# Order and room of the first transfers in an eight-core transformer layer: conditioning slices, x and the first FFN weights

**Profiler page.** One profiled execution on the slowest core, in us unless ns is written; L12 is line 12 of the kernel. 1 busy time (PEld: TensorE's weight loads), 2 busy tenths in 40 slices (PEclk: granted clock), 3 DMA queues, 4 the chain that ended last, 5 costly groups with the idle time before them and its releaser, 6 DMA issues.

```text
span 2009.3 us, 35770 instructions; the slowest of 8 cores (1996.2 to 2009.3 us)
## 1 busy us (share of the span) xinstructions
PE 1827.6 (91%) x12580; PEld 963.4 (48%) x12580; DVE 1138.8 (57%) x2066; ACT 733.7 (37%) x1201; POOL 332.8 (17%) x418
## 2 busy tenths in 40 slices
PE   3379999999977999999999999969996999999998
PEld 0134444444436766766766654434342444444443
DVE  0265666666674555555555532586445766666666
ACT  4321111111174565655566668832317111111110
POOL 0000000000004444444355420340000000000000
PEclk9989999999988999999999999979997999999999
DMA  9730343333463113103103225129851111122105
GB/s 231 126 67 1 68 79 65 53 53 58 78 186 85 38 44 69 48 29 65 52 30 65 59 59 127 22 53 169 219 147 32 32 32 32 32 56 40 32 1 168
DMA packets 47518, 145.80 MB, mean 73 GB/s; under 512 B 5192, under 2 KB 6384, under 8 KB 40432
## 3 DMA queue, kind: packets, MB, share of 16 engines
q0 software_dynamic: 8928, 74.45, 21.2%
q1 hardware_dynamic: 38416, 69.05, 11.4%
HBM read 184.37 MB, written 33.56 MB: 108 GB/s over the span
## 4 chain that ended last, share of the span: by engine, by line
PE 81%; DMA 6%; ACT 4%; issue 3%; DVE 3%; SPq 1%; POOL 1%; DVEq 0%; ACTq 0%; POOLq 0%
PE psum L525 69%; PE psum L1054 6%; PE psum L1003 4%; DMA arena<-wblob 2%; SPq L180 1%; DMA xspill<-arena 1%; DMA arena<-zgate 1%; DMA arena<-xT 1%; POOL arena L1290 1%; PE psum L919 1%; DVE arena L659 1%; ACT arena L1016 1%; ACT arena L666 1%; PE psum L1101 0%; DVE arena L730 0%
## 5 line engine op out<-in xcount | busy, mean ns | idle before, releaser
L525 PE MATMUL psum<-arena 128*128 128x512 bf16 (+4 forms) x8868 | 1586.7, 337 | 152.7 <-DMA arena<-wblob 32.9
L525 PEld LDWEIGHTS psum<-arena 128*128 128x128 bf16 (+1 forms) x8868 | 776.4, 99 | 933.5 <-issue 244.7
L730 DVE SCALAR_TENSOR_TENSOR arena<-psum,arena 128x512 f32<-128x512 f32 x704 | 479.8, 743 | 3.6 <-PE psum L525 3.3
L706 ACT ACTIVATE arena<-psum 128x512 f32<-128x512 f32 x176 | 104.9, 597 | 775.3 <-PE psum L525 456.0
L1016 ACT ACTIVATE arena<-psum 128x1024 bf16<-128x1024 f32 (+1 forms) x288 | 273.2, 974 | 134.0 <-PE psum L1003 99.9
L709 DVE TENSOR_TENSOR arena<-arena,psum 128x512 bf16<-128x512 f32 x176 | 120.9, 688 | 337.1 <-PE psum L525 333.6
L180 POOL DMA_DIRECT2D arena<-wblob x62 | 33.8, 545 | 1129.6 <-PE psum L525 1121.9
L1054 PE MATMUL psum<-arena 128*128 128x129 bf16 x2176 | 169.9, 220 | 3.8 <-DVE arena L1073 2.3
L1054 PEld LDWEIGHTS psum<-arena 128*128 128x128 bf16 x2176 | 133.8, 97 | 39.4 <-issue 28.7
L1003 PE MATMUL psum<-arena 64*128 64x256 bf16 (+1 forms) x1152 | 105.5, 268 | 16.9 <-ACT arena L1086 8.2
L1029 DVE TENSOR_TENSOR arena<-arena 128x256 bf16<-128x256 bf16 (+1 forms) x184 | 74.8, 431 | 37.4 <-ACT arena L1016 28.8
(11 more groups left out here) (75 smaller groups left out, 746.3 us busy)
## 6 DMA issues: line engine op xcount, KB each, us to landing
arena<-wblob POOLq DMA_DIRECT2D x22, 1536.0 KB, 13.0
arena<-wblob POOLq DMA_DIRECT2D x32, 1024.0 KB, 10.9
zgate<-arena SPq DMA_DIRECT2D x64, 256.0 KB, 2.4
arena<-zgate SPq DMA_DIRECT2D x64, 256.0 KB, 14.3
arena<-xT SPq DMA_DIRECT2D x4, 2048.0 KB, 27.1
xspill<-arena SPq DMA_DIRECT2D x4, 2048.0 KB, 9.0
arena<-xspill SPq DMA_DIRECT2D x8, 1024.0 KB, 18.3
outT<-arena SPq DMA_DIRECT2D x32, 256.0 KB, 2.9
```

What stands on the lines that cost most here:

```text
L525: e.matmul(out_ap, l, r, start=s0, stop=s1),
L706: ta = B.op("act", lambda e, sap=sap, gb=gb: e.activation(sap[:], psum[:, gb, :], AF.Silu), deps=sdeps + [tg])
L730: tx = B.op("dve", lambda e, d=d, db=db, tsl=tsl: e.scalar_tensor_tensor(xT[:, d, tsl], psum[:, db, :], hg[:, d:d + 1], xT[:, d, tsl], ALU ...
```

**Starting point.**

- median of 3 runs: 2011.44 us (2010.51 to 2012.56)
- the profiled execution's own time: 2010.96 us
- its span, slowest core (all cores 1996.2 to 2009.3): 2009.3 us
- PE busy: 1827.6 us (91%)
- DVE, ACT, POOL busy: 57%, 37%, 17%
- chain that ended last, by engine: PE 81%, DMA 6%, ACT 4%
- DMA, arena<-wblob on that chain: 2% of the span
- clock granted to PE, mean over the cores: 0.974 to 0.977

**Reference program.**

```python
mod = (silu(c) @ w_ada + b_ada).reshape(b, 9, d)
sh0, sc0, g0, sh1, sc1, g1, sh2, sc2, g2 = [mod[:, j] for j in range(9)]
h = rmsnorm(x) * (1 + sc0) + sh0
x = x + 0.5 * g0 * ((silu(h @ w_ffn1_gate) * (h @ w_ffn1_up)) @ w_ffn1_down)   # d_ff = 2816
# then: attention and spatial gating from one projection, merged, added to x; then a second FFN
...
```

**Modification.** Slices 0 to 5 of the conditioning matrix get places of their own: four in the room of `hT` (the normalised x), two in the work area. They stand at the end of the blob, and the slot rotation starts with the weights of FFN groups 0 and 1 and slice 6. The transfers of the opening wait for one another: x tile 0 and slice 0 first; slice 1 behind x tile 0, slice 2 behind slice 0, slice 3 behind slice 1, group 0 behind slice 2, slice 4 behind group 0, x tile 1 behind slice 3, slice 5 behind x tile 1, x tile 2 behind slice 4, x tile 3 behind slice 5, group 1 behind x tile 2, slice 6 behind group 1. The norm of tile T is built just ahead of unit (0, T) in place of all four first; the write to `hT` waits for the matmuls of slices 0 to 3. The first unit of group 1 is built with the lookahead that the other units have, `hid` has 4 buffers for 2, the bias round trip (`tw`) waits for x tile 3, and the scheduler reckons with 310 bytes per ns for 230.

```diff
--- before.py
+++ after.py
@@ -226,7 +226,7 @@
             if t.sem is None:
                 t.end = s + c + (200.0 if e == "pe" else 100.0)
             else:
-                link[0] = max(link[0], s + 1500.0) + t.nbytes / 230.0
+                link[0] = max(link[0], s + 1500.0) + t.nbytes / 310.0
                 t.end = link[0] + 1000.0
             out.append(t)
             for u in t.users:
@@ -313,14 +313,9 @@
     return np.ascontiguousarray(W[:, c0:c1].reshape(8, 128, n).transpose(1, 0, 2).reshape(128, 8 * n))
 
 def slice_plan():
-    order = []
-    for i in range(4):
-        order.append(("ada", i))
-    order.append(("ffn1", 0))
-    order.append(("ada", 4))
-    order.append(("ada", 5))
-    nxt = 6
-    for g in range(1, NFG):
+    order = [("ffn1", 0), ("ffn1", 1), ("ada", 6)]
+    nxt = 7
+    for g in range(2, NFG):
         order.append(("ffn1", g))
         if nxt < 18:
             order.append(("ada", nxt))
@@ -350,7 +345,7 @@
     w_ada = inp["w_ada"][0]
     w_in = inp["w_in"][0]
     parts = []
-    for kind, i in slice_plan():
+    for kind, i in slice_plan() + [("ada", i) for i in range(6)]:
         if kind == "ada":
             a = _pk(w_ada, 512 * i, 512 * i + 512)
         elif kind in ("ffn1", "ffn2"):
@@ -427,7 +422,7 @@
     cA_d = nc.dram_tensor("cA", [128, NA], F32, kind="ExternalInput").ap()
     cB_d = nc.dram_tensor("cB", [128, NB], F32, kind="ExternalInput").ap()
     cC_d = nc.dram_tensor("cC", [32, 264], F32, kind="ExternalInput").ap()
-    wb_d = nc.dram_tensor("wblob", [128, WTOT], F32, kind="ExternalInput").ap()
+    wb_d = nc.dram_tensor("wblob", [128, WTOT + 6 * 4096], F32, kind="ExternalInput").ap()
     out_d = nc.dram_tensor("outT", [D, S], F32, kind="ExternalOutput").ap()
     scr_h = nc.dram_tensor("ebscr", [8, 384], BF16, kind="Internal")
     xs_d = nc.dram_tensor("xspill", [NT, 128, 8 * TB], F32, kind="Internal").ap()
@@ -486,14 +481,19 @@
 
         wsem = [B.new_sem("wslot") for _ in range(NSLOT)]
         W = {"next": 0, "load": {}, "rel": {}}
+        s_a0 = [B.new_sem("ada0") for _ in range(6)]
+        ada_view, ada_load, lead = {}, {}, {}
+
+        def ada_early(i, deps=()):
+            ada_view[i] = view(H_OFF + 8192 * i if i < 4 else P_OFF + 32768 + 8192 * (i - 4), BF16, 4096)
+            ada_load[i] = B.dma("pool", ada_view[i][:], wb_d[:, WTOT + 4096 * i:WTOT + 4096 * i + 4096], s_a0[i], deps)
 
         def w_ensure(i):
             while W["next"] <= i and W["next"] < len(plan):
                 j = W["next"]
                 assert j < NSLOT or (j - NSLOT) in W["rel"], (j, plan[j])
                 deps = W["rel"].get(j - NSLOT, []) if j >= NSLOT else []
-                if j == 0:
-                    deps = list(deps) + [x_tok[0], x_tok[1], x_tok[2]]
+                deps = list(deps) + lead.get(j, [])
                 n = slice_size(plan[j][0])
                 W["load"][j] = B.dma("pool", slots[j % NSLOT][:, 0:n], wb_d[:, offs[j]:offs[j] + n],
                                      wsem[j % NSLOT], deps)
@@ -532,7 +532,24 @@
         t_cC = B.dma("sp", cC[0:32, :], cC_d, s_c)
         t_cl = [t_cA, t_cv, t_cC]
         xsem = [B.new_sem("xload") for _ in range(NT)]
-        x_tok = [B.dma("sp", xT[:, :, T * TB:(T + 1) * TB], xT_v[:, :, T * TB:(T + 1) * TB], xsem[T]) for T in range(NT)]
+        x_tok = []
+        for T in range(NT):
+            if T == 1:
+                ada_early(0)
+                ada_early(1, [x_tok[0]])
+                ada_early(2, [ada_load[0]])
+                ada_early(3, [ada_load[1]])
+                lead[0] = [ada_load[2]]
+                w_ensure(0)
+                ada_early(4, [W["load"][0]])
+            if T == 2:
+                ada_early(5, [x_tok[1]])
+            xd_ = [ada_load[2 + T]] if T else []
+            if T == 3:
+                lead[1] = [x_tok[2]]
+                w_ensure(1)
+                lead[2] = [W["load"][1]]
+            x_tok.append(B.dma("sp", xT[:, :, T * TB:(T + 1) * TB], xT_v[:, :, T * TB:(T + 1) * TB], xsem[T], xd_))
 
         t_const = B.op("dve", lambda e: e.memset(ones_b[:], 1.0))
         t_ebz = B.op("dve", lambda e: e.memset(ebrow[0:8, :], 0.0))
@@ -555,15 +572,19 @@
         te = B.op("act", lambda e: e.activation(ebrow[0:8, 127:383], psum[0:8, 7, 0:256], AF.Exp), deps=[tb, t_ebz])
         bank_rd[7].append(te)
         s_eb = B.new_sem("eb")
-        tw = B.dma("sp", scr_h.ap(), ebrow[0:8, :], s_eb, deps=[te])
+        tw = B.dma("sp", scr_h.ap(), ebrow[0:8, :], s_eb, deps=[te, x_tok[3]])
         t_eb = [B.dma("sp", EB2[k:k + 1, :, :], bass.AP(scr_h, 127 - k, [[0, 1], [384, 8], [1, 256]]), s_eb, deps=[tw]) for k in range(128)]
 
         mod_tok = {}
         mod_sl = []
         ada_bank = [lambda: 7]
+        ada_rd = []
 
         def ada_slice(i):
-            slot, lt = w_get(("ada", i))
+            if i < 6:
+                slot, lt = ada_view[i], ada_load[i]
+            else:
+                slot, lt = w_get(("ada", i))
             w = slot[:, 0:4096].rearrange("p (k n) -> p k n", k=8)
             bank = ada_bank[0]()
             tok = None
@@ -571,7 +592,10 @@
                 tok = mm_group(psum[:, bank, sub:sub + 1],
                                [(w[:, kc, sub * 128:(sub + 1) * 128], sc_bf[:, kc:kc + 1]) for kc in range(8)],
                                [lt, t_sc], bank, sig=(sub == 3))
-            w_release(("ada", i), [tok])
+            if i >= 6:
+                w_release(("ada", i), [tok])
+            else:
+                ada_rd.append(tok)
             t = B.op("dve", lambda e, i=i, bank=bank: e.tensor_tensor(
                 modT[:, 4 * i:4 * i + 4], psum[:, bank, 0:4], cA[:, A_BADA + 4 * i:A_BADA + 4 * i + 4], ALU.add),
                 deps=[tok] + t_cl)
@@ -669,11 +693,11 @@
                 return th
             return block
 
-        def ffn_phase(name, h_tok, hg, ada_iter, final_out, epilogue=None, early=None, init=()):
+        def ffn_phase(name, h_tok, hg, ada_iter, final_out, epilogue=None, early=None, init=(), pre=None, nhid=2):
             gu_pe = [[] for _ in range(NT)]
             w_rd = [[] for _ in range(NFG)]
             sgb = Rot([palloc(F32, TB) for _ in range(2)], init)
-            hid = Rot([palloc(BF16, 2 * TB).rearrange("p (j t) -> p j t", j=2) for _ in range(2)], init)
+            hid = Rot([palloc(BF16, 2 * TB).rearrange("p (j t) -> p j t", j=2) for _ in range(nhid)], init)
             gbanks, ubanks, dbanks = Rot([0, 1]), Rot([2, 3]), (db1 if name == "ffn1" else Rot([4, 5, 6, 7]))
             x_last = {}
             out_toks = []
@@ -742,14 +766,15 @@
             for i, (g, T) in enumerate(units):
                 cur = nxt
                 more = i + 1 < len(units)
-                defer = early is not None and more and units[i + 1] == (1, 0)
-                if more and not defer:
+                if pre is not None and more and units[i + 1][0] == 0:
+                    pre(units[i + 1][1])
+                if more:
                     nxt = open_gu(*units[i + 1])
                     emit_gu(*units[i + 1], nxt, (0,))
                 if i == 0 and early is not None:
                     early()
                 last_pe = emit_down(g, T, cur, range(0, 4))
-                if more and not defer:
+                if more:
                     emit_gu(*units[i + 1], nxt, (1,))
                 last_pe = emit_down(g, T, cur, range(4, NCH))
                 if epilogue is not None and g == NFG - 1:
@@ -758,9 +783,6 @@
                     w_release((name, g), w_rd[g])
                     if ada_iter is not None:
                         ada_iter(g)
-                if defer:
-                    nxt = open_gu(*units[i + 1])
-                    emit_gu(*units[i + 1], nxt, (0, 1))
             return rots_out(sgb, hid), out_toks
 
         s_out = B.new_sem("out")
@@ -769,12 +791,17 @@
         preset()
         db1 = Rot([4, 5, 6, 7])
         ada_bank[0] = lambda: db1.next()[1]
-        nb0 = make_norm(modT[:, 0:8], der[:, 0:8], ada_bank[0], P_OFF, nrs=4)
-        st0 = [nb0(T, [x_tok[T], t_const], [], [], phase="stats") for T in range(NT)]
-        tk = None
-        for i in range(4):
-            tk = ada_slice(i)
-        mod_finish0(0, tk)
+        nb0 = make_norm(modT[:, 0:8], der[:, 0:8], ada_bank[0], P_OFF, nrs=2)
+        h_tok0 = [None] * NT
+
+        def norm0(T):
+            info = nb0(T, [x_tok[T], t_const], [], [], phase="stats")
+            if T == 0:
+                for i in range(4):
+                    ada_slice(i)
+                mod_finish0(0, None)
+            h_tok0[T] = nb0(T, [x_tok[T], t_const], mod_tok[0], ada_rd[0:4], phase="apply", info=info)
+
         ada_next = [6]
 
         def early0():
@@ -783,8 +810,6 @@
             mod_finish0(1, tk)
 
         def ada_iter(g):
-            if g == 0:
-                return
             if ada_next[0] < 18:
                 i = ada_next[0]
                 ada_next[0] += 1
@@ -798,8 +823,8 @@
```

(6 more changed lines are left out.)

**Outcome.** Change in run time: -0.60%.

The changed kernel takes 1998.1 us (median) against 2010.97 us for the kernel before in the same comparison: a ratio of 0.9940, 95% interval 0.9927 to 0.9952. It is 12 to 13 us faster; 42 us had been forecast.

What follows compares the result with a forecast made beforehand. Where the change acts, transfers were taken to bound the kernel, PE nearly idle. Group 1 starting near 105 us, against 150.5, won 45 us, less 3 for reloads, wrong guesses and restarts: 2011.4 - 42 = 1969 us, range 1958 to 1984.

Steps and rivals of the forecast that it cites:

- wrong guesses: Opening: the scheduler's mistaken estimates, one of three items that together were to cost 3 us of the 45 us won.
- The first tile: Opening: some 13 MB land in about 43 us, apply takes 8, FFN matmuls start near 53 us instead of 88.5.
- the 320 taken: Opening: transfer rate assumed in GB/s, against 339 while x loads and some 310 of float32 read while slices load.
- The landing of tile 3: Opening: some 25.5 MB make 80 us, with the start 82 us, for the last tile of x.
- The failed step: Group 0: after 82 us, statistics 8, apply 8, gate and up matmuls 7; group 1 begins near 105 us, against 150.5.
- PE restarting: Between the tiles of group 0: PE resumes at a lower rate, one of three items sharing a 3 us loss.
- The rival: Opening: chained transfers fall to 210 GB/s, tile 3 lands near 124 us, time 2016 us; chance of slower 0.04.
- wait for group 1: Opening: the chain's second stand, from 137.6 us for weights whose slot group 0 held; a separate slot was to help.

**Why the prediction was wrong.**

**Main cause.** The change takes away 28 us of waiting ahead of the first FFN unit and 13 us ahead of group 1, and loses some 37 of these 41 again inside group 0, because the statistics of tiles 1 to 3 no longer run in the waiting time. Before, x was asked for first, and the Square, ones-matmul, Ln and Exp of all four tiles (26 to 58 us) were done while the conditioning slices still came in, up to 78.6 us. The last of these Exp, in the kernel before:

```profile
57.42 0.63 ACT L648 ACTIVATE arena<-arena 128x512 f32<-128x512 f32 x1
```

After, on the slowest core, x tiles 1 to 3 land at 67, 78 and 97 us, and each tile's statistics and apply step stand between the units: gate matmuls of tiles 1, 2 and 3 start at 88, 116 and 137 us. In the mean of the cores the first Silu of tile 0 came 27.9 us earlier and that of tile 3 19.6 us later. What shows the cause: with x asked for at once and all norms ahead, the rooms, the early group 1 and the number kept, the time fell to 0.9803 of before; with x at once alone it was 0.9927, with the norms ahead alone 0.9894, with neither 0.9940. Both have to be undone, since early data is of no use to statistics that stand behind the units, and statistics placed ahead cannot run before the data. With x at once, moving only the statistics ahead brought 0.9826, nearly all of it.

**Where the time gained comes from.** With the scheduler's rate put back to 230 the changed kernel took 0.9998 of before. So the measured gain is there only with a number that had been passed over but for 3 us of "wrong guesses": alone it gives 7 us (0.9965), all behind the start of the attention; with the moved transfers it also puts tile 3's squares earlier and gives 12, of which 7 arise in the opening. Which instructions make the later part is not shown.

**The first tile.** FFN matmuls were forecast near 53 us and started at 63.56 on the slowest core, at 60.1 in the mean of the cores. Slice 3 was to be there at 43 us and landed at 54.0 and 50.5. "Part of group 0" was in fact all of it: slice 4, which waits for group 0, was issued at 47.59 us, ahead of slice 3's landing. The rate was lower too: until that landing some 14.4 MB were moved where 13 had been reckoned, casting transfers counted as the float32 that they read, at 279 GB/s on that core and 299 in the mean for the 320 taken. This term was mis-sized by 7 us in the mean and 10 on the slowest core; the mechanism was right.

**The landing of tile 3.** Forecast 82 us, measured 97.0 on the slowest core and 94.1 in the mean. Until then 27.5 to 29.0 MB were moved by core, where 25.5 had been reckoned: all of group 1, and a part of slice 6, came before it. The rate was 296 GB/s on the slowest core and 305 in the mean. Two to three MB too few and a rate too high each took their part.

**The failed step.** The forecast let x tile 3 land at 82 us, added 8 us for its statistics, 8 for its apply step and 7 for its 32 gate and up matmuls, and had group 1 begin near 105 us; measured, its first matmuls came near 145 (estimated: tile 3 from 136.69 us, 8.5 us for its gate and up). This takes tile 3's norm as free to begin when its data lands, with nothing of tiles 1 and 2 on the way. The profile after shows 40 us from landing to first gate matmul, not 16: in the cycle from tile 2 to tile 3 (20.9 us), 9.1 us are tile 2's matmuls, and only behind them come table load, Ln and Exp (some 3) and the apply step (8.3). The profile of before had the warning in it: all statistics were done by 58 us, in time that cost nothing, and the change moves three quarters of them out of it. The durations of one norm were right; their place was not.

**PE restarting.** Counted with a share of 3 us for three things. Between 80 and 140 us the granted clock was 0.69, 0.83 and 0.83 in the three windows, means of stretches at 1.2 and at 2.4 GHz, with PE busy 12 to 14 us in 20; with x at once and norms ahead it was 1.00 in the same stretch with PE busy throughout. The weight loads of tile 2's gate matmuls are 0.43 us apart from 115.8 to 119.6 us and 0.22 from then on. Gate and up of tile 2 took 9.1 us for the 7 forecast. So about 2 us for each of three tiles, all of it a consequence of the gaps.

**The rival.** The forecast's way to end slower was that the chained transfers drop to 210 GB/s. By core they held 292 to 322 up to the landing of tile 3, and the chain alone was not what cost most: undone by itself it gave no gain that could be measured. The price was in the work that hung on it.

**What was right.** The wait for group 1 did go, and after it PE ran without a break. With the order of x and the norms of before kept, rooms of their own, early groups and number together gave 39 to 40 us (0.9803), close to the 42 forecast, but in part by luck: only 28 of them had arisen by the first Silu of group 10 (501.3 us for 529.5, mean of the cores), where the forecast put all. The other 11 came later, and the number alone had given 7 of that kind.

**What to carry to other kernels.**

When data is moved earlier, ask what ran in the waiting time that goes away, and whether it still has a place off the path; here 8 us of statistics a tile were free before and stood in series after. Moves in what is loaded and in what is computed should be tried apart and together: two edits worth 9 us and at most some 3 singly were worth 27 together. And where a kernel orders itself by an estimate, a change of that estimate is a change of its own: measure it alone, for it can carry the whole gain.

**What the runs showed of the hardware.**

A granted clock of 1.00 in a window does not say that the matmuls in it ran at 2.4 GHz. In the kernel before the weight loads of the first FFN matmuls follow one another every 0.43 us from 88.88 to 94.00 us (the matmuls have 512 columns: 1.2 GHz), and the window over them says 1.00 (the third number from the end):

```profile
80.00:100.00 20.00, 10.04 (x33) 3.84 (x34) 13.60 (x21) 13.71 (x20) 0.53 (x1) 1.00 0.53 89
...
93.58 0.15 PEld L525 LDWEIGHTS psum<-arena 128*128 128x128 bf16 x1 [0.28 <-issue]
94.00 0.15 PEld L525 LDWEIGHTS psum<-arena 128*128 128x128 bf16 x1 [0.28 <-issue]
```

In the changed kernel it is the same from 63.94 to 68.21 us, with 0.97 for 60 to 80 us. PE had done little before in both. With x at once and the norms ahead, too, the loads are 0.43 us apart from 77.60 to 80.57 us, in a window of 1.00. The Trainium skill, TensorE: Matmul & The Clock Gate, section "Wait — 56ns, not 53.3ns?", gives 426.7 ns from start to start at 512 columns for the cold array and 215.7 for the warm one; the spacing of 0.43 us agrees with the first.

Chaining the transfers, two or three in flight and each issued on another's landing, cost no rate that the traces show. From 2.4 us to the landing of the last x tile the changed kernel moved 292 to 322 GB/s by core, mean 305, casting transfers counted as the float32 that they read. The kernel before, with four transfers of x asked for at once, moved 303 to 311 by core until its seventh transfer of weights had landed (83 to 85 us). What is lost are moments: where two landings fall together, nothing is on the way. On core 5 of the changed kernel x tile 0 and slice 2 had both landed by 26.6 us, and the next two transfers were issued from 26.48 to 27.65 us; the window between (DMA share and GB/s last):

```profile
26.60:28.75 2.15, 1.33 (x3) 0.31 (x3) 0.00 (x0) 1.68 (x4) 0.93 (x2) 1.00 0.00 0
```

The Trainium skill, DMA: Bandwidth & Descriptors, section "Specifications", puts the limit of memory for one core at about 358 GB/s; the 339 GB/s of the kernel before lies below it, and the most that any run here moved in the window of 20 to 40 us was 343, on a core of the kernel before with the scheduler's number changed.
